# Twelve up-gate units, the last two without attention tiles, and the gelu batch planned beside them

## What was changed

The units `upg` 10, 11, 22 and 23 of each window get weight 0 in place of 0.8, so that the attention tiles are shared out among the other units. The planned times of the six gelu instructions move from 1.7 to 8.6 us after the twelfth unit's end to 1.8 us before it up to 5.7 us after it; the end of the batch, where the exp table is loaded again, is planned as before (at least 9.0 us after the unit's end).

```diff
+CALM = 10
...
         for k in range(12):
-            self.unit("upg", f, k, 0.8)
+            self.unit("upg", f, k, 0.8 if k < CALM else 0.0)
...
         for k in range(12, 24):
-            self.unit("upg", f, k, 0.8)
+            self.unit("upg", f, k, 0.8 if k < 12 + CALM else 0.0)
...
                         t = T["upg", f, 12 * half + 11]
                         for n, c0 in enumerate(range(12 * half, 12 * half + 12, 2)):
-                            yield t + (1.7, 2.7, 4.2, 5.3, 7.0, 8.6)[n]
+                            yield t + (-1.8,-0.3,1.2,2.7,4.2,5.7)[n]
```

## What the kernel has to compute

```python
h = rms_norm(x, norm1_g[l]);  proj = h @ w_in[l]          # lru_x | lru_gate | q | k | v
out_a = gelu(lru_gate) * rg_lru(causal_dwconv(lru_x, ...))
out_b = diff_attention(q, k, v, rel_bias, lam, ...)        # two softmax maps per head, T5 bias
x = x + concat([out_a, out_b]) @ w_out[l]
h = rms_norm(x, norm2_g[l])
gate, val = split(h @ ffn_w_up[l], 2)                      # 3072 + 3072 columns
gate = causal_dwconv(gate, ffn_conv_w[l], ffn_conv_b[l])   # width 3
x = x + (gelu(gate) * val) @ ffn_w_down[l]
return rms_norm(x, final_norm_g)
```

## Baseline

| | us |
|---|---|
| median of three runs | 1962.7 |
| lowest and highest of the three | 1884.22, 2072.46 |
| profiled execution | 1846.19 |
| its span (slowest core) | 1844.6 |
| spans of the eight cores | 1833.3 to 1844.6 |
| TensorE matmul busy | 1730.1 (94%) |
| VectorE busy | 1108.3 (60%) |
| ScalarE busy | 1079.0 (58%) |
| chain that ended last: TensorE, VectorE, issue, ScalarE, DMA | 63%, 11%, 10%, 8%, 6% |

### Its profile

The page is one execution under the profiler, slowest core; times in us unless marked ns, Lnnn a source line. Parts: engine busy times, 40 slices in busy tenths (PEclk is TensorE's granted clock), DMA queues, the critical chain, the costliest instruction groups (busy, mean ns, idle before and its releaser), DMA issues.

```text
span 1844.6 us, 34543 instructions; the slowest of 8 cores (1833.3 to 1844.6 us)
## 1 busy us (share of the span) xinstructions
PE 1730.1 (94%) x9650; PEld 851.8 (46%) x9650; DVE 1108.3 (60%) x2229; ACT 1079.0 (58%) x1858; POOL 413.5 (22%) x606
## 2 busy tenths in 40 slices
PE   7778999998999999999899999999999999999997
PEld 5334444554445545444344544455444555544445
DVE  3675766366763566737674578725877247663753
ACT  3474766465855677624584476735876458662641
POOL 1012211332312222124221313113331023013200
PEclk9899999999999999999999999999999999999999
DMA  9664496878876453448544363533634326234543
GB/s 195 199 123 78 108 195 121 163 167 229 185 212 165 123 188 115 154 132 208 197 150 142 122 206 136 174 118 121 206 115 155 115 100 221 99 115 157 190 141 131
DMA packets 65766, 284.58 MB, mean 154 GB/s; under 512 B 5424, under 2 KB 7600, under 8 KB 47792
## 3 DMA queue, kind: packets, MB, share of 16 engines
q1 hardware_dynamic: 43072, 237.80, 38.4%
q0 software_dynamic: 22512, 44.57, 15.8%
HBM read 282.87 MB, written 44.04 MB: 177 GB/s over the span
## 4 chain that ended last, share of the span: by engine, by line
PE 63%; DVE 11%; issue 10%; ACT 8%; DMA 6%; POOL 1%; DVEq 0%; ACTq 0%; SPq 0%; POOLq 0%
PE pb L681 32%; PE pb L763 17%; PE pb L819 5%; PE pb L804 5%; DMA xp<-x 4%; PE pb L738 2%; DMA ring<-wa 2%; ACT PT L1012 1%; DVE tL L1370 1%; ACT aT L1056 1%; PE pb L716 1%; DVE pb L1416 1%; DVE H L1214 1%; ACT tG L936 1%; DVE aT L1306 1%
## 5 line engine op out<-in xcount | busy, mean ns | idle before, releaser
L681 PE MATMUL pb<-H,ring 128*128 128x512 bf16 x4000 | 947.8, 382 | 35.0 <-ACT tG L936 14.0
L681 PEld LDWEIGHTS pb<-H,ring 128*128 128x128 bf16 x4000 | 384.6, 98 | 480.7 <-issue 83.3
L1012 ACT ACTIVATE PT<-pb 128x512 bf16<-128x512 f32 (+3 forms) x640 | 338.4, 533 | 371.7 <-DVE pb L1416 245.3
L763 PE MATMUL pb<-aT,ring 128*128 128x512 bf16 x1464 | 349.0, 379 | 2.1 <-DVE xp L1324 2.1
L819 PE MATMUL pb<-Va,PT 128*128 128x129 bf16 x2176 | 228.2, 220 | 39.5 <-ACT PT L1012 37.6
L819 PEld LDWEIGHTS pb<-Va,PT 128*128 128x128 bf16 x2176 | 170.0, 98 | 198.2 <-issue 77.1
L1324 DVE TENSOR_TENSOR xp<-pb,xp 128x512 f32<-128x512 f32 x125 | 85.9, 690 | 228.2 <-PE pb L763 161.8
L804 PE MATMUL pb<-qz,KT 128*128 128x512 bf16 (+3 forms) x640 | 222.9, 349 | 0.0
L1536 POOL TENSOR_TENSOR tN<-tN 128x512 f32<-128x512 f32 x105 | 134.5, 1281 | 375.6 <-ACT tN L996 374.6
L763 PEld LDWEIGHTS pb<-aT,ring 128*128 128x128 bf16 x1464 | 141.6, 98 | 146.7 <-issue 3.6
L1282 DVE SCALAR_TENSOR_TENSOR tG<-tG,prm 128x512 f32<-128x512 f32 x192 | 145.8, 759 | 82.1 <-ACT tG L936 72.5
(11 more groups left out here) (119 smaller groups left out, 1461.1 us busy)
## 6 DMA issues: line engine op xcount, KB each, us to landing
ring<-wa SPq DMA_DIRECT2D x118, 1024.0 KB, 4.9
ring<-wd SPq DMA_DIRECT2D x46, 768.0 KB, 4.2
xp<-x SPq DMA_DIRECT2D x60, 512.0 KB, 7.4
ring<-wa POOLq DMA_DIRECT2D x25, 1024.0 KB, 11.8
wa<-ring SPq DMA_DIRECT2D x17, 1024.0 KB, 10.3
out<-xp SPq DMA_DIRECT2D x28, 512.0 KB, 6.9
ring<-wd POOLq DMA_DIRECT2D x18, 768.0 KB, 8.0
wd<-ring SPq DMA_DIRECT2D x8, 768.0 KB, 8.5
```

The lines of the kernel that those rows point to most:

```text
L681: last = e.matmul(bank(j)[:], lhsT=slab(n)[:, kk * 512 + c * 128:kk * 512 + (c + 1) * 128], rhs=rhs[:, kk, :], start=(kk == 0), stop=(kk = ...
L763: last = e.matmul(bank(j)[:], lhsT=slab(n)[:, kk * 128:(kk + 1) * 128], rhs=aT[:, kk, :], start=(kk == 0), stop=(kk == 23))
L1012: e.activation(out=PT[:, N % 3, 0:cols], in_=banks[N % 2][:, 0:cols], func=AF.Exp).then_inc(SEM["a_exp"], 1)
```

## Timing with the edit

Slower: a run takes 0.82% more time than it did.

On the chip on which both were timed, the changed kernel took 1879.03 us (median of 21 runs, 1860.90 to 2101.45) and the kernel before 1884.22 us (21 runs, 1861.63 to 2091.21). In part of the runs of either kernel some cores show a lower granted clock and take longer, and the ratio of 1.0082 (95% interval 1.0055 to 1.0108), 0.8% slower, leaves out only the slowest of these: 15 of the 18 runs of the changed kernel that count still have cores at 0.960 to 0.973, and for the kernel before the clocks of these runs are not on record. In the profiled execution the span is 1864.9 us, and the eight cores take 1849.1 to 1864.9 us.

The account below looks back on a forecast made before the run. TensorE was taken to bound the kernel, ScalarE close at gelu batches. A 10 us gain against 2 to 4 us more exp waits gave some 7 us less (0.4%), 1839 from 1846 profiled; likeliest timed 1948 us, range 1836 to 1985.

Parts of the forecast that it names:

- What bounds the kernel there: Around the gelu batches: TensorE bounds, ScalarE comes close, busy 15.19 and 14.91 us in the sixteen behind one batch.
- The gain of 10 us from waits behind the batches: Behind gelu batches: TensorE waits less for Tanh, val and up-gate read-outs; ceiling some 20 us, half taken as gain.
- The denser attention tiles, 2 to 4 us more waiting for exps: In the remaining units: same tiles about 5% denser, so TensorE's 37.6 us of waits for exps grow 2 to 4 us.
- that the table load and the first gelus beside the last two units cost nothing: At the last two up-gate units: load and first two or three gelus start alongside, so later read-outs come less late.
- the other case: Last two units' read-outs: three banks fail to cover 2.34 us; 1.5 us lost per batch, about 1.3% more; no separate chance.
- The level of 1948 us: Whole kernel: likeliest time, a little below 1955 us, which is the median of three widely spread runs less 0.4%.

## Afterwards

### Why the prediction was wrong

The forecast was 0.4% less; 0.8% more was measured. The main cause: ScalarE works in planned order. Each window has two batches of six gelus, one beside the end of each twelve up-gate units. The change put a table load (1.28 us) and a gelu (1.06 us) ahead of the read-outs of the last up-gate unit but one, and another gelu (1.05 us) ahead of those of the last. TensorE has three banks for the dense units and waits for the ones that are not yet read out: on the profiled core these waits rose from 14.0 to 40.6 us. With only the gelus put back to their old times, and the last two units still without attention tiles, the kernel took 0.9984 of the time before (0.9964 to 1.0004), where the full change took 1.0082 (1.0055 to 1.0108); with only the second half's gelus put back it took 1.0022. With all gelus put back and the table load alone ahead of the read-outs it took 1.0001 (0.9973 to 1.0028), so the load by itself is not enough; the gelus ahead of the read-outs make the loss.

- **What bounds the kernel there: right.** TensorE, with ScalarE close behind it in the batches (busy 15.19 and 14.91 of 16 us behind one of them before).
- **The gain of 10 us from waits behind the batches: right in size.** (Its own 1.5 us for each of sixteen batches make 24 us, not the 20 of which 10 is half.) On the profiled core the waits for a Tanh read-out (4.2 us) and for an `lrux` read-out (1.4 us) ended, those for the gelu of the gate fell from 5.4 to 2.4 us, and those for the `val` product from 8.6 to 7.3 us: 9.9 us together. With the weights alone the same waits still made 18.9 us (19.6 before), so this gain belongs to the earlier gelus.
- **The denser attention tiles, 2 to 4 us more waiting for exps: wrong in sign, small.** TensorE's wait for exps fell from 37.6 to 31.6 us. With the weights alone it was 31.0 us and the kernel no slower than before (0.9984).
- **The step that failed: that the table load and the first gelus beside the last two units cost nothing.** The forecast held the other case, a wait of 1.5 us in each of sixteen batches with 24 us in all, as the way to the other side and left it out of the sum. It is what happened: the wait for an up-gate read-out rose from 14.0 to 40.6 us, 26.6 us more, of which 15.1 stand at the products behind the second batches and 10.8 at `gate` and `lrux` behind the first. Less the 9.9 and 6.0 us above that makes 10.7 us, near the growth of TensorE's idle time (1844.6 - 1730.1 = 114.5 us before, 1864.9 - 1738.0 = 126.9 us after). An estimate could have shown it beforehand: two units without tiles last 3.45 us (`upg` 22 and 23 after), and beside them ScalarE was given the load, two gelus and the four read-outs, which in the trace after (0.48 and 0.66 us for the two of a unit, back to back) make 1.28 + 2.0 + 2.3 = 5.6 us.
- **Why the second batch pays most: read from the order of the units, not tried by itself.** Behind the first stand eight units of eight matmuls, behind the second a block-diagonal product of one matmul between every two `val` units. Between `upg` 23 and the unit that wants its bank stand one `val` unit and one such product, not two units, so `val` 9 wants the bank of `upg` 23 some 2 us after that unit ends. The stretch behind the second batch lost 16.2 us over the windows, the one behind the first 4.9 us.
- **Lost clock, which the forecast did not have.** The mean granted clock of the eight cores fell from 0.9869 to 0.9838. One minus that, times the mean span (1840.6 and 1856.2 us), is 24.1 us before and 30.1 us after: an estimate of 6 of the 16 us by which the cores' spans grew. On the profiled core TensorE was busy 7.9 us longer with the same instructions.
- **The level of 1948 us.** It leaned on three scattered runs of the kernel before with a median of 1962.7 us; over 21 runs that median is 1884.22 us. The level says nothing of the change.

The Trainium skill ("ScalarE: Activation LUTs", What ACT_TABLE_LOAD costs) gives 1283 ns for the load and, with a drain, 2.66 us for a switch. The 1.28 us agrees; the whole switch does not: in the trace of the changed kernel the read-out before one load ended at 735.18 us and the gelu behind it started at 736.49, 1.31 us later.

### What to carry to other kernels

Before work is moved ahead in an engine's fixed order, add up what then stands before each read-out that frees a bank, and compare it with the time until the matmul that wants that bank; count banks in jobs, since short jobs use up the lead as fast as long ones. A free share of an engine beside the stretch says nothing of this. When a change has two parts, run them apart: here the units without attention tiles alone took 0.9984 of the time and the earlier gelus alone 1.0374, and neither number says what the two do together (1.0082).

### What the runs showed of the hardware

A wait of little more than a microsecond and a half, right behind a shorter one, was followed by half the granted clock. In the changed kernel, after waits of 0.59 us (before one matmul) and 1.62 us for the read-outs of `upg` 22 and 23, eight matmuls took 3.35 us, against 1.89 us for eight at full clock; in the busy times of these stretches the granted clock is the third value from the end (columns: start and end, length, busy time of TensorE, its weight load, VectorE, ScalarE and GpSimd, granted clock, DMA share, GB/s):

```profile
739.50:741.40 1.90, 0.35 (x1) 0.03 (x1) 1.40 (x2) 1.90 (x4) 1.01 (x4) 1.00 1.01 418
741.40:743.00 1.60, 1.53 (x5) 0.61 (x6) 1.50 (x3) 1.60 (x3) 0.00 (x0) 0.60 0.02 5
743.00:744.80 1.80, 1.80 (x6) 0.65 (x5) 0.51 (x1) 0.80 (x1) 0.00 (x0) 0.50 0.00 0
744.80:747.00 2.20, 2.20 (x11) 0.93 (x9) 1.38 (x2) 1.66 (x3) 0.61 (x1) 0.92 0.00 0
```

0.50 is 1.2 of 2.4 GHz. One minus the granted clock, over the last three of these stretches, is 0.64 + 0.90 + 0.18 = 1.7 us, an estimate of what the lower clock cost on top of 2.2 us of waits. In the same batch before, a single wait of 0.72 us was followed by eight matmuls in 1.89 us, at full clock:

```profile
735.26 1.89 PE L681 MATMUL pb<-H,ring 128*128 128x512 bf16 x8 [0.72 <-ACT tL L1040]
```

The length of the wait alone does not decide it. One window later in the changed kernel a longer one was followed by full clock too:

```profile
951.29 1.89 PE L682 MATMUL pb<-H,ring 128*128 128x512 bf16 x8 [2.14 <-ACT tG L937]
```

On the six cores with complete records the changed kernel has 42 waits of 1.6 to 2.1 us at this place (`val` 9, seven windows); the eight matmuls behind were slowed in 16 of them, and of batches with the same waits some cores show it and others do not. With the earlier gelus alone the 42 waits there were 3.5 to 5.9 us, and the matmuls behind were slowed in all 42. What decides it was not tried.
